# The first mixer's chunk 0 beside the samples' state reads, and the samples' outer products as single-pass products over stacked rows

**Profile.** How to read it: one execution, slowest core, us unless ns; L and a number is a source line. 1 busy time by engine, 2 the same in 40 slices (tenths; PEclk the granted TensorE clock), 3 DMA queues, 4 the chain that set the end, 5 groups by cost and what they waited for, 6 DMA issues and landing times.

```text
span 1778.2 us, 23233 instructions
## 1 busy us (share of the span) xinstructions
PE 1687.4 (95%) x8756; PEld 1404.2 (79%) x8757; DVE 1243.9 (70%) x1173; ACT 952.2 (54%) x831; POOL 88.2 (5%) x105
## 2 busy tenths in 40 slices
PE   7999788899999999989999999999999999999994
PEld 4687667699999878758888888888888888888873
DVE  2348455465655622458888888888888888889896
ACT  0334122243333233137777777777777777777762
POOL 3100230000000000010000000000000000000200
PEclk8999799999999998989999999999999999999997
DMA  6633220478886541349999999999999999999990
GB/s 225 208 112 111 82 68 13 135 267 303 292 252 197 175 154 48 134 182 377 376 360 401 371 368 391 370 377 381 357 398 372 366 392 370 374 380 373 384 374 27
DMA packets 217428, 484.51 MB, mean 272 GB/s; under 512 B 7606, under 2 KB 38475, under 8 KB 217315
## 3 DMA queue, kind: packets, MB, share of 16 engines
q1 hardware_dynamic: 205648, 439.99, 68.1%
q0 software_dynamic: 10880, 41.36, 6.8%
q10 hardware_dynamic: 830, 2.21, 0.3%
HBM read 452.43 MB, written 31.24 MB: 272 GB/s over the span
## 4 chain that ended last, share of the span: by engine, by line
PE 89%; DVE 6%; issue 3%; ACT 2%; DMA 0%; DVEq 0%; ACTq 0%; SPq 0%
PE ps L1917 85%; PE ps L1914 4%; DVE split_w L1266 2%; DVE sb L1266 1%; ACT split_w L1147 1%; DVE sb L1823 0%; ACT sb L1194 0%; DMA sb<-in_x_sample 0%; ACT sb L1211 0%; DVE sb L1889 0%; DVE sb L1897 0%; DVE sb L1898 0%; DVE sb L1607 0%; DVE sb L1814 0%; ACT sb L1056 0%
## 5 line engine op out<-in xcount | busy, mean ns | idle before, releaser
L1266 DVE TENSOR_TENSOR split_w<-half_slots,split_w 128x2048 fp32r<-128x2048 f32 x330 | 753.0, 2290 | 183.6 <-ACT split_w L1147 104.7
L1917 PE MATMUL ps<-split_w,split_xe 128*128 128x512 f32 x2688 | 638.5, 393 | 7.5 <-DVE split_w L1266 6.8
L1147 ACT ACTIVATE split_w<-half_slots 128x2048 fp32r<-128x2048 f32 x288 | 551.4, 1920 | 167.9 <-PE ps L1917 167.6
L1917 PEld LDWEIGHTS ps<-split_w,split_xe 128*128 128x128 f32 x2688 | 500.1, 188 | 115.8 <-DVE split_w L1266 11.4
L1917 PE MATMUL ps<-sb 128*128 128x264 f32 (+10 forms) x2000 | 431.9, 377 | 34.6 <-DVEq L1526 8.0
L1917 PEld LDWEIGHTS ps<-sb 128*128 128x128 f32 (+6 forms) x2000 | 325.7, 193 | 130.5 <-issue 72.1
L1917 PE MATMUL ps<-split_w,split_he 128*128 128x512 f32 x1344 | 316.6, 391 | 3.0 <-DVE split_he L1266 3.0
L1917 PEld LDWEIGHTS ps<-split_w,split_he 128*128 128x128 f32 x1344 | 252.6, 189 | 56.5 <-DVE split_he L1266 4.1
L1917 PE MATMUL ps<-x_hi,split_w 128*128 128x264 f32 x896 | 164.2, 285 | 3.1 <-DVE x_lo L1266 3.1
L1917 PEld LDWEIGHTS ps<-x_hi,split_w 128*128 128x128 f32 x896 | 139.6, 190 | 3.4 <-issue 3.4
L1064 ACT ACTIVATE split_w<-half_slots 128x2048 fp32r<-128x2048 f32 x42 | 80.3, 1914 | 93.7 <-PE ps L1917 93.7
(11 more groups left out here) (232 smaller groups left out, 614.1 us busy)
## 6 DMA issues: line engine op xcount, KB each, us to landing
half_slots<-in_moe_w_gu SPq DMA_DIRECT2D x184, 1024.0 KB, 6.9
half_slots<-in_moe_w_down SPq DMA_DIRECT2D x104, 1024.0 KB, 7.6
late_half<-in_moe_w_gu SPq DMA_DIRECT2D x40, 1024.0 KB, 7.0
half_slots<-in_ffn_w_gu SPq DMA_DIRECT2D x28, 1024.0 KB, 6.4
half_slots<-in_ffn_w_down SPq DMA_DIRECT2D x14, 1024.0 KB, 6.2
sb<-in_a_w_in SPq DMA_DIRECT2D x6, 2048.0 KB, 8.4
sb<-in_w_out SPq DMA_DIRECT2D x4, 2048.0 KB, 7.8
x_sent_rows<-sb POOLq DMA_DIRECT2D x4, 2048.0 KB, 12.1
```

The source lines that it names most:

```text
L1147: act.activation(split_w[:, off % SPLITS, 0, :], halves[half], ACT.Copy).then_inc(sig("unit_hi"), 1)
L1266: return dve.tensor_tensor(o, x0, x1, op)
L1917: return pe.matmul(o, l, r, start=start, stop=stop)
```

**Old kernel.**

| what | before |
| --- | --- |
| median of 3 runs (lowest to highest) | 1777.67 us (1774.49 to 1778.34) |
| profiled execution, its span | 1780.01 us, 1778.2 us |
| busy TensorE, VectorE, ScalarE, GpSimd | 95%, 70%, 54%, 5% |
| chain that ended last: TensorE, VectorE, issue, ScalarE | 89%, 6%, 3%, 2% |
| TensorE busy, granted clock, 190 to 200 us | 7.39 us, 0.60 |
| the same, 200 to 210 us | 4.60 us, 0.84 |
| the same, 210 to 220 us | 9.11 us, 0.50 |
| the same, 230 to 240 us | 10.00 us, 1.00 |

**Computes.**

```python
def gdn_chunked(q, k, v, g, beta, S0):          # the prompt: 256 tokens
...
    A = jnp.where(strict, jnp.einsum('bnhik,bnhjk->bnhij', kb, kc) * decay, 0.0)
    sol = lax.linalg.triangular_solve(eye + A, rhs, left_side=True, lower=True)
...
def gdn_recurrent(q, k, v, g, beta, S0):        # 8 samples, one token each
    def step(S, inp):
        qt, kt, vt, gt, bt = inp
        S = S * jnp.exp(gt)[..., None, None]
        u = bt[..., None] * (vt - jnp.einsum('bhk,bhkv->bhv', kt, S))
        S = S + jnp.einsum('bhk,bhv->bhkv', kt, u)
        return S, jnp.einsum('bhk,bhkv->bhv', qt, S)
```

**Change tried.** Chunk 0's masks and its first products are issued before the samples' reads. The reads of heads 0 to 2 stand between the products q times k and the transposes of the keys, those of heads 3 to 5 behind the transposed first inverse. The samples' small steps follow in the preparation and in levels 1 and 2. The 8 rows of an outer product become 24: keys in the parts high, high, low and updates in the parts high, low, high, so that a product in the type fp32r replaces the f32 one. The six outer products stand in levels 3 to 6 of chunk 0 and 2 and 3 of chunk 1. The tails are copied by ScalarE into a place of their own behind two of the masks' buffers, and the wait for their write moves from the first use of "attnT" to that of "XT". GpSimd decays the states of two heads before the updates are there. The read of the memory tokens at the start stands behind that of the first weights.

```diff
EARLY = 6
+OUTER_AT = [(0, 3), (0, 4), (0, 5), (0, 6), (1, 2), (1, 3)]
 OUT_BANKS = (0, 1, 6, 2, 3, 4, 5, 7)
...
         add(("tail", c), (1, 2, 3, 6, 7)[c])
-    for n in range(2):
...
                     add(("qk", n, i), (7, 4)[i])
+                if n == 0:
+                    for i in range(2):
+                        add(("sread", i), i)
                 for i in range(2):
...
                     add(("xinit", n, i), 5 + i)
+                if n == 0:
+                    add(("sgate",), 7)
+                    for i in range(2):
+                        add(("krow", i), 4 + i)
+                    add(("sdot",), 6)
+                    add(("sreadT",), 7)
                 for s in range(1, 7):
...
                         for i in range(2):
-                            add(("vtok", n, i), 6 + i)
-                    if n == 0:
+                            add(("vtok", n, i), 4 + i)
+                    if (n, s) == (0, 2):
                         for i in range(2):
-                            add(("outer", s - 1, i), 6 + i)
+                            add(("urow", i), 6 + i)
+                    if (n, s) in OUTER_AT:
+                        for i in range(2):
+                            add(("outer", OUTER_AT.index((n, s)), i), 6 + i)
                     if s > 1:
...
         at[0] += 16
+        part_sel = place(16)
         pcol1 = place(85)
...
         S = place(H, P)
-        tails = place(CONV, base=g0)
+        tails = place(CONV, base=g0 + 2 * H * P)
         memT = place(KT, MEM, base=g0 + CONV)
...
         prow = place(2, P, base=lent0)
-        krow = place(H, P, base=lent0 + 6144)
...
+        krow = place_r("krow", H, P, base=lent0 + 6144)
+        urow = place_r("urow", H, P, base=lent0 + 6912)
+        udiag = place_r("udiag", 2, NS * P, base=lent0 + 7680)
+        K3 = 3 * NS
         sv0 = lent0 + 9728
...
         read_rows = place(H * P, base=lent0 + 12288 + H * NS * KQ)
+        row_hi = place_r("row_hi", H * P, base=lent0 + 12288 + H * NS * KQ + H * P)
         s_eg, s_be, s_sk, s_u, s_o, s_kq = (place(H, NS, base=sv0 + 48 * i) for i in range(6))
+        s_k3 = place(H, K3, base=lent0 + 10152)
+        s_u3 = place(H, K3, base=lent0 + 10304)
         Kc = [place(NS, MT, DX, base=2 * SLAB), place(NS, MT, DX, base=lent0 + 6144)]
...
                     sp.dma_start(as_slab(ring[slot], k, cols), src).then_inc(landed[slot], 16)
+                    if what == ("in", 0, 6):
+                        sp.dma_start(memrows[0], a["mem_prompt"][0].rearrange("(t p) d -> p t d", p=P)).then_inc(sig("mem0_landed"), 16)
...
             sp.dma_start(xrows[0:NS, TT, :], a["x_sample"].rearrange("b t d -> (b t) d")).then_inc(sig("x_landed"), 16)
-            sp.dma_start(memrows[0], a["mem_prompt"][0].rearrange("(t p) d -> p t d", p=P)).then_inc(sig("mem0_landed"), 16)
             mixer_slabs(0)
...
             pool.wait_ge(sig("state_landed"), 16)
-            pool.wait_ge(sig("s_step"), 4)
             st = state.rearrange("p (b h) v -> p b h v", h=H)
-            def prepare_outer(h):
+            def decay(h):
+                pool.tensor_tensor(st[:, :, h, :], st[:, :, h, :], s_eg[:, h, :].unsqueeze(2).to_broadcast([P, NS, P]), ALU.mult).then_inc(sig("state_decayed"), 1)
+            def spread(h):
                 if h >= 2:
                     pool.wait_ge(bank_full[bank_of[("outer", h - 2, 1)][0]], bank_of[("outer", h - 2, 1)][1] + 1)
-                ud = udiag[0:NS, h % 2, :].rearrange("p (b v) -> p b v", b=NS)
...
+                ud = udiag[0:K3, h % 2, :].rearrange("p (b v) -> p b v", b=NS)
+                pool.tensor_tensor(ud, urow[0:K3, h, :].bitcast(F32).unsqueeze(1).to_broadcast([K3, NS, P]),
+                                   part_sel[0:K3, 0:NS].unsqueeze(2).to_broadcast([K3, NS, P]), ALU.mult).then_inc(sig("udiag_ready"), 1)
+            pool.wait_ge(sig("s_eg_ready"), 1)
+            wait_full(pool, "sread", 1)
+            decay(0)
+            decay(1)
+            pool.wait_ge(sig("s_step"), 4)
+            spread(0)
+            spread(1)
             for h in range(2, H):
-                prepare_outer(h)
+                decay(h)
+                spread(h)
             pool.wait_ge(sig("state_new"), H)
...
-            for n in range(2):
+            nr = PADT + NS
+            for n in range(5):
+                nt_ = min(4, CT - 4 * n)
+                free(act.activation(tails[0:nr, 4 * n * P:(4 * n + nt_) * P], take(act, "tail", n)[0:nr, 0:nt_ * P], ACT.Copy), "tail", n)
+            for n in range(5):
+                bank, before = bank_of[("tail", n)]
+                act.wait_ge(bank_free[bank], before + 1)
+            act.sem_inc(sig("tails_ready"), 1)
+            def read_out(n):
                 free(act.activation(read_rows[0:KQ, 3 * P * n:3 * P * n + 3 * P], take(act, "sread", n)[0:KQ, 0:3 * P], ACT.Copy), "sread", n)
-            src = take(act, "sgate")
-            act.activation(s_eg.rearrange("p h b -> p (h b)"), src[:, 0:H * NS], ACT.Exp).then_inc(sig("s_eg_ready"), 1)
             for n in range(TT):
...
                 act.activation(eglast, glast, ACT.Exp).then_inc(sig("tok_exp"), 1)
+                if n == 0:
+                    read_out(0)
+                    src = take(act, "sgate")
+                    act.activation(s_eg.rearrange("p h b -> p (h b)"), src[:, 0:H * NS], ACT.Exp).then_inc(sig("s_eg_ready"), 1)
+                    read_out(1)
                 for s in range(2, 7):
...
             dve.tensor_copy(row_pick[0:32, :], ident[0:32, 0:2 * H])
+            dve.tensor_reduce(part_sel[0:K3, 0:NS], ident[0:K3, 0:K3].rearrange("p (a b) -> p b a", a=3), AX_X, ALU.add)
+            step(dve.tensor_reduce(part_sel[0:K3, NS:NS + 2], ident[0:K3, NS:K3].rearrange("p (a b) -> p a b", a=2), AX_X, ALU.add))
+            dve.tensor_scalar(part_sel[0:K3, NS:NS + 2], part_sel[0:K3, NS:NS + 2], -1.0, None, ALU.mult)
             dve.tensor_copy(row_pick[32:64, :], ident[32:64, 32:32 + 2 * H])
...
             conv_samples(2)
-            nr = PADT + NS
...
             dve.wait_ge(sig("conv_silu"), CT + 3)
...
             q_s, k_s, v_s = (qkv[:, H * i:H * i + H, SEQ:] for i in range(3))
+            dve.tensor_copy(s_k3.rearrange("p h (a b) -> p h a b", a=3), k_s.unsqueeze(2).to_broadcast([P, H, 3, NS]))
             step(tt_(s_kq, q_s, k_s, ALU.mult))
             dve.sem_inc(sig("s_step"), 1)
-            src = take(dve, "sgate")
...
+            def stacked_rows(rows, name, minus):
+                for n in range(2):
+                    src = take(dve, name, n)[0:K3, 0:3 * P]
+                    hi = row_hi[0:K3, 3 * P * n:3 * P * n + 3 * P]
+                    step(dve.tensor_copy(hi, src))
+                    free(dve.scalar_tensor_tensor(rows[0:K3, 3 * n:3 * n + 3, :].rearrange("p a b -> p (a b)"), hi.bitcast(F32), part_sel[0:K3, minus:minus + 1], src, ALU.mult, ALU.add), name, n)
+            def sample_gates():
+                src = take(dve, "sgate")
+                dve.wait_ge(sig("s_eg_ready"), 1)
+                free(dve.tensor_copy(s_be, src[:, H * NS:2 * H * NS].rearrange("p (h b) -> p h b", h=H)), "sgate")
+                stacked_rows(krow, "krow", NS)
+            def sample_outputs():
+                rd = take(dve, "sreadT")[:, 0:H * KQ].rearrange("p (h c) -> p h c", h=H)
+                step(tt_(s_sk, rd[:, :, 0:NS], s_eg, ALU.mult))
+                step(tt_(s_o, rd[:, :, 32:KQ], s_eg, ALU.mult))
+                step(tt_(s_u, v_s, s_sk, ALU.subtract))
+                step(tt_(s_u3.rearrange("p h (a b) -> p h a b", a=3), s_u.unsqueeze(2).to_broadcast([P, H, 3, NS]), s_be.unsqueeze(2).to_broadcast([P, H, 3, NS]), ALU.mult))
+                dot = take(dve, "sdot")[:, 0:H * NS].rearrange("p (h b) -> p h b", h=H)
+                step(tt_(s_sk, dot, s_u3[:, :, 0:NS], ALU.mult))
+                free(tt_(mixT[:, 0:H, SEQ:], s_o, s_sk, ALU.add), "sreadT")
+                settle("s_step", ("sreadT",))
+                bank, before = bank_of[("sdot",)]
+                dve.sem_inc(bank_free[bank], 1)
+            def sample_rows():
+                stacked_rows(urow, "urow", NS + 1)
+                settle("s_step", ("krow", 0), ("krow", 1), ("urow", 0), ("urow", 1))
             st = state.rearrange("p (b h) v -> p b h v", h=H)
...
                 dve.wait_ge(bank_free[bank], before + 1)
-                if n == 0:
-                    dve.wait_ge(sig("conv_out"), 48)
                 for i in range(2):
...
+                if n == 0:
+                    dve.wait_ge(sig("conv_out"), 48)
                 step(tt_(XT, AT, stage_mask[:, 0, :].unsqueeze(1).to_broadcast([P, H, P]), ALU.mult))
...
                 dve.sem_inc(sig("XT_ready"), 1)
+                step(tt_(attnT, attnT, causalT.unsqueeze(1).to_broadcast([P, H, P]), ALU.mult))
+                for i in range(2):
+                    free(tt_(pair(attnT, i), pair(attnT, i), take(dve, "qk", n, i)[:, 0:3 * P], ALU.mult), "qk", n, i)
```

(104 more changed lines are left out.)

**Estimate beforehand.** TensorE was taken to bound the first layer's recurrent mixer, mostly waiting for VectorE there. Gains of 14 + 9 - 2 + 2.5, about 24 us, gave 1754 us, range 1746 to 1763.

**After the run.** The edit saved 1.3% of the run time.

The changed kernel takes 1755.51 us (median of 4 runs, 1746.86 to 1756.66), the kernel before in the same comparison 1778.01 us (1774.49 to 1779.15). The ratio is 0.9866 with a 95% interval of 0.9831 to 0.9901: faster by 22.5 us. A second comparison of the same two kernels gave 1757.23 us and 0.9885 (0.9854 to 0.9916).

A forecast was written before the change was run, and what follows sets the result against it.

The forecast's parts named there:

- The overlap: Before chunk 0's first level: samples' reads and steps overlap its preparation, 33.1 us shrink to about 19, gaining 14 us.
- its rival: Experiments' rival, tails to chunk 0's first level: clock is the gain; with reads ahead, 32 us or more; no chance given.
- The levels: Chunk 0: four levels gain 1.2 us each, levels 1 and 2 take about 5.5 each; 9 us gained together.
- Chunk 1: Chunk 1 of the first mixer takes two outer products over and loses 2 us.
- The start: Kernel start: TensorE waits 3.44 us for the first weights; with the memory rows behind them, 2.5 us back.
- time saved here should reach the end nearly whole: After the first layer's mixer: one serial stretch of matrix products, chain of waits 89% TensorE, so savings nearly all stay.
- The slower way: First mask step waits for tails' writes; if near 198 us and levels run at half clock, 1796 us; slower 0.02.

The follow-up runs named there:

- four variants of the changed kernel: Changed kernel with, in turn: memory read first, 1759.23 us; outer products as f32, 1760.06; samples' reads ahead of chunk 0, 1759.39; those reads done twice, 1759.7.

**Why the prediction was right, and which of its terms were not.**

The time fell by 22.5 us where 24 were forecast, in the range. The main cause is what the forecast put first: TensorE no longer does the samples' reads and steps by themselves before chunk 0, and so no longer stands idle there. From the transposes of the convolution's last rows (the tails) to the first level of chunk 0 it took 36.4 us before and 21.7 after, a gain of 14.7 us of the 30.1 that the first mixer and the start gained together. TensorE's idle time in it fell from 9.9 to 0.6 us. Its busy time fell by 5.3: its granted clock was 1.00 instead of 0.84, and twelve transposes now stand behind the first level's start.

- **The overlap: 14 us forecast, 13.5 measured, and 1.2 more ahead of it.** The forecast let 33.1 us, from the reads' start to the first level, shrink to about 19; from the masks to the first level it is now 19.6 (169.25 to 188.87). With the reads put back ahead of chunk 0 the stretch from the tails grew from 21.7 to 28.0 us, so 6.3 of the 14.7 us belong to the place of the reads. The other 8.4 were there without it: the samples' small steps, on which TensorE spent 7.05 us before (188.24 to 195.29), now fit beside a preparation that is no longer for them (15.3 us from the masks to the first level with the reads ahead, 15.5 before), and the products behind the tails' transposes begin 2.1 us after these instead of 3.3, because they no longer wait for VectorE's copies of the tails. Reads done twice cost 10.9 us more, so that beside the preparation the reads still cost 4.6; 3.5 had been forecast.
- **The clock in that stretch** is a part of the gain and not its rival: of the 6.3 us of the reads, 3.1 are as many products at a clock of 1.00 instead of 0.89, and 3.2 are filled idle time. With the reads ahead TensorE waited 2.71 us for VectorE and then worked from 190 to 200 us at a granted clock of 0.50, the lower of its two levels (1.2 and 2.4 GHz); with the reads kept in their holes as well it was 1.00 there. The Trainium skill, "TensorE: Matmul & The Clock Gate", section "What's actually happening", says that "the default state is throttled, and activity releases the throttle". These two traces agree in part: where activity had no hole the clock stayed up, but in the ten us at 0.50 the profile has TensorE busy throughout, and that did not release it.
- **The levels: 9 us forecast for chunk 0, 7.9 measured.** A level with the single-pass product was put at 4.5 us and takes 4.43. With the products back at f32 over the same rows it took 5.68 us: 1.25 longer, just as the pair of products (1.98 against 0.73 us). So TensorE's passes set such a level, not VectorE's addition. Levels 1 and 2 were put at 5.5 us each and take 13.9 us together (16.9 before): TensorE waits 2.44 and 1.55 us there for VectorE, which does the samples' steps between its own. The forecast's sum is wrong here: four levels at 1.2 us and 16.9 less 11 make 10.7 and not 9, so that its 9 came near by luck.
- **Chunk 1: a loss of 2 us forecast, a gain of 0.3 measured.** Its levels grew by only 0.7 us for two products more, and the preparation ahead of them became 1 us shorter; why was not tested.
- **The start, mis-sized: 2.5 us forecast, 7.2 measured.** TensorE's wait for the first weights fell from 3.44 to 1.01 us as forecast, and its idle time up to the tails by 2.5. What the sum left out is the clock: it was granted 0.98 instead of 0.95 up to there, and the same 730 products were busy 154.71 us instead of 159.42, 4.7 less. With this read alone moved in the old kernel the tails began at 167.18 us instead of 174.39, and the kernel took 1772.83 us against 1777.04, ratio 0.9973 (0.9959 to 0.9988). This varies from run to run: a second trace of the changed kernel has the tails at 168.86, which makes it 5.5.
- **What failed: "time saved here should reach the end nearly whole".** Of 30.1 us 6.8 did not. From the end of the first mixer (the sums of its norm) to the second layer's scores the changed kernel takes 326.9 us (323.6 before), and from the router's first product to the experts' first 28.3 us (23.5 before), with the same instructions at a lower granted clock. Both come again in a second trace of the changed kernel (326.9 and 27.9), and with only the memory read moved the old kernel kept its 323.6 and 23.5. The routing stretch goes with the new mixer in all eight traces: 27.9 to 28.7 us in six with it, 23.5 in two without. The first stretch does not: four variants of the changed kernel took 322.1 to 324.1 us for it, and the one that has the whole new mixer and only the memory read back in its old place took 323.7. Why the clock falls there was not settled, and chance is not excluded: one of eight executions of the changed kernel took 1746.86 us at a mean clock of 0.982, the other seven 1753.87 to 1758.09 at 0.975 to 0.977.

The mechanism of the gain was right, but the total came so near by luck, because two errors cancel: the terms of the first mixer and the start add up to 30.1 us where 23.5 were summed, 4.7 of it at the start, and 6.8 us were not booked behind. The slower way that the forecast named, the masks held up by the tails' write, did not come: VectorE waited 0.98 us for it, until 177.28 us and not until 198. By whole times the parts are not told apart: each variant of the changed kernel took 1759.2 to 1760.1 us, with intervals that overlap with that of the changed one. The shares above are those of the traces.

**What to carry to other kernels.**

Where one engine waits in a chain of small steps, put independent work of that engine into the waits, and size the gain by the stretch from the first step to the next stage, not by the busy time moved: 10.7 us of reads still cost 4.6. Look at the clock behind a wait as well as at the wait: 2.4 us less of waiting at the start of this kernel brought a later point forward by 5.5 to 7.2 us, and the time by 4.2. Book a gain of a stage to the end only after comparing the stretches behind it: the same instructions can lose part of it to the clock.

**What the hardware showed that I had not expected.**

- The clock of a stretch can repeat closely in two traces of a program. From the first mixer's end to the scores two traces of the changed kernel took 326.89 and 326.86 us, and two with the old mixer 323.59 and 323.60, though the latter stretch began 7 us apart. The same section of the Trainium skill says that the cold time at a kernel's start varies from run to run; there this case agrees (the tails at 167.16 and 168.86 us in two traces of the same kernel), in those later stretches it did not vary between two traces. Over whole executions it did: the mean clock of the changed kernel's eight was 0.975 to 0.982.
- An f32 outer product over 24 rows holds a level as long as one over 8 rows (5.68 and 5.67 us): the number of rows cost nothing, the passes cost 1.25 us a pair.
